# A hybrid diffusion layer on one core: block inverses in rectangles, fillers around the choice of rows, and three output tiles added on chip

## The chip, the cores and the metric

The kernel runs on one core of one Trainium2 chip. Its engines are TensorE (PE; its weight loads are PEld), VectorE (DVE), ScalarE (ACT), GpSimd (POOL) and SyncE (SP), which issues most DMAs; SPq and POOLq are the queues of issues. The metric is the device time of one execution in microseconds (us). Three runs took 1364.81, 1365.34 and 1366.64, median 1365.34.

## The reference

One layer in float32 on 1024 latent tokens and 256 context tokens of width 1024.

```
h = modulate(rms_norm(x)); conv features q, k, v, x, B, C     # one input projection, short conv
o = gated DeltaNet of q, k, v   (4 heads of 128, both directions, context first)
y = Mamba-2 SSD of x, B, C      (8 heads of 64, both directions)
x = x + gate * rms_norm(concat(norm(o), norm(y)) @ w_out)
aff = softmax(h2 @ router_w); gate, idx = top_k(aff.T, 128)   # 16 experts, 128 rows each
ye = (silu(xs @ w_gate) * (xs @ w_up)) @ w_down * gate        # xs = h2[idx]
out = x + gate2 * rms_norm(zeros.at[idx].add(ye))
```

DeltaNet needs, per chunk and head, the inverse of a triangular matrix I + L.

## The kernel before, in words

The program is written by hand, one instruction stream for each engine, with semaphores between them. The order in a stream is the order of the code, and an engine that waits holds everything behind it. It has these stages: modulation and input projection; convolutions; the scan; output projection with the second norm and the router logits; choice of rows; 16 experts; the final sum.

**Scan.** A chunk is a tile of 128 tokens, and there are 8 latent and 2 context tiles (NT = 10). The 20 steps alternate between direction 0 (forward) and direction 1 (backward). The triangular matrices are inverted in blocks of 32 (BL, NB = 4 blocks): the 32 x 32 diagonal blocks are solved ahead for all tiles on VectorE and written to DRAM (`xy_dram`, X and its transposed counterpart Y; `batch_out` near line 1636); in the scan, `load_xy` (line 813) fetches them onto the diagonals of X and Y. AT is the strictly triangular rest, loaded by `load_at` and multiplied by the decay in `block_a`. Then per step, all for four heads at once: `block_w` W = AT X, `block_vy` W Y, `block_p` Y <- Y - WY, `block_vp` W Y = Q, `block_vq` W Q, `block_y` Y <- Y + WQ, and Y is the inverse used by `solve`. The products go to a PSUM bank of the direction (bA: ps0, ps1), ScalarE copies W and Q out (`evac`). TensorE's order in a step is fixed by the loop at line 516: the products of the next step's inverse stand between those of the step's own state. `per_head` (line 416) issues four 128 x 128 products; each float32 product is two instructions in the trace. SP's loop at line 868 loads AT, X and Y, then gates, masks, qk and kt for two steps ahead, and stores the step's output.

**After the scan** (line 985 on): SP loads the first tile, stores the last but one scan output, loads the two halves of `w_out`, then the second tile, then stores the last scan output. VectorE waits for all scan stores (`scan_stored`, line 1412) before the second tile's first pass (line 1345).

**Choice of rows** (lines 1437 to 1467): 16 rounds of max, max_index and match_replace on VectorE find 128 rows per expert, TensorE turns the lists (lines 1134, 1137), GpSimd gathers the rows.

**Experts** (lines 1139 to 1199): gate and up product, SwiGLU, down product (line 1175) into banks ps4 and ps5, scaling (line 1482), scatter-add into `y_dram`. The last two experts' rows aren't scattered: their rows are gathered from `y_dram`, summed, normed, added to gathered rows of x2, and written last by two row scatters (line 1560), one after the other. Where the last two experts share a row, the product with `same` (line 1192) adds one's result to the other's.

**End** (lines 1041 to 1046, 1485 to 1504, 1553): SP loads eight tiles of `y_dram` into `yt`, ScalarE makes each tile's root, VectorE scales it, GpSimd adds it to `out` by an accumulating DMA (`added`).

`hold(bank, n)` (line 399) issues n products of 256 columns whose result nobody reads.

## Time and profile before

| what | value |
|---|---|
| median of three runs | 1365.34 us |
| the profiled execution | 1367.46 us |
| its span, first to last instruction | 1365.7 us |
| busy PE, PEld, DVE, ACT, POOL | 1234.1, 720.3, 761.6, 433.8, 220.8 us |
| mean granted clock of TensorE | 0.958 |
| chain of waits by engine | PE 73%, DVE 9%, DMA 9%, issue 3%, SPq 3%, ACT 2% |

The busy time of an engine counts over the whole span, whatever limits a stage; the chain of waits is followed back from the last instruction. The scan lies at about 550 to 762 us, the output projection up to 930, the choice of rows up to 979, the experts up to 1344. The granted clock has two levels, 1.2 GHz (0.50) and 2.4 GHz (1.00).

### The profile page before, as it was taken

How to read it: one execution, taken by the hardware profiler on the slowest of the kernel's cores; microseconds unless marked ns; L12 is line 12 of the kernel's file. 1: busy time of each engine (PE TensorE's matmuls, PEld its weight loads, DVE VectorE, ACT ScalarE, POOL GpSimd, SP SyncE). 2: the span in 40 equal slices, each digit the busy share in tenths (PEclk: the TensorE clock that was granted, in tenths of full speed). 3: DMA queues.
4: the chain of work that ended last, by engine and by line, in shares of the span. 5: the costliest groups of instructions: out<-in, count | busy, mean ns of one | idle time of the engine just before them, and what ended most of it. 6: DMA issues, size and time to landing. Idle time of an engine off the chain costs nothing.

```text
span 1365.7 us, 14721 instructions
## 1 busy us (share of the span) xinstructions
PE 1234.1 (90%) x5454; PEld 720.3 (53%) x5454; DVE 761.6 (56%) x1111; ACT 433.8 (32%) x1107; POOL 220.8 (16%) x206
## 2 busy tenths in 40 slices
PE   4999999999999999889999779981399999999993
PEld 3555555455455555789999534441144444444441
DVE  5299889887927777488788456647500101010024
ACT  5333242313111113577777335531011010110122
POOL 0300000010000021266566000000101101010112
PEclk9999999999999999999999989995599999999996
DMA  9823454552152441567766734528289999999967
GB/s 364 278 77 103 130 154 141 144 168 87 39 169 50 108 83 42 141 173 211 228 202 191 278 138 185 185 78 298 101 313 338 337 338 330 343 322 353 320 227 163
DMA packets 207533, 270.71 MB, mean 198 GB/s; under 512 B 75053, under 2 KB 124198, under 8 KB 207462
## 3 DMA queue, kind: packets, MB, share of 16 engines
q1 hardware_dynamic: 187118, 210.97, 47.7%
q0 software_dynamic: 14272, 52.43, 12.8%
q10 hardware_dynamic: 6072, 6.35, 1.3%
q8 instruction: 44, 0.72, 0.2%
q14 instruction: 27, 0.22, 0.1%
HBM read 217.75 MB, written 51.97 MB: 197 GB/s over the span
## 4 chain that ended last, share of the span: by engine, by line
PE 73%; DVE 9%; DMA 9%; issue 3%; SPq 3%; ACT 2%; POOL 0%; POOLq 0%; ACTq 0%; DVEq 0%
PE ps L1948 23%; PE ps L1156 13%; PE ps L1116 8%; PE ps L418 7%; PE ps L1175 6%; DVE arena L2315 3%; DMA y_dram<-arena 2%; DMA tok_dram<-arena 2%; DMA arena<-ada_w 1%; PE ps L1847 1%; PE ps L502 1%; PE ps L475 1%; PE ps L476 1%; PE ps L1145 1%; DMA out<-arena 1%
## 5 line engine op out<-in xcount | busy, mean ns | idle before, releaser
L1948 PE MATMUL ps<-arena 128*128 128x512 f32 (+1 forms) x1072 | 423.6, 553 | 0.0
L1948 PEld LDWEIGHTS ps<-arena 128*128 128x128 f32 x1072 | 201.3, 190 | 199.7 <-issue 194.6
L1156 PE MATMUL ps<-arena 128*128 128x512 f32 x512 | 227.0, 596 | 1.4 <-ACT arena L1298 1.4
L2315 DVE SCALAR_TENSOR_TENSOR arena<-arena,taps 128x1024 f32<-128x1024 f32 x160 | 207.3, 1296 | 5.5
L1156 PEld LDWEIGHTS ps<-arena 128*128 128x128 f32 x512 | 96.5, 191 | 117.0 <-issue 115.0
L418 PE MATMUL ps<-arena 128*128 128x128 f32 x1080 | 132.2, 277 | 10.0 <-DVE arena L637 4.3
L1473 DVE TENSOR_TENSOR arena<-arena,ps 128x512 f32<-128x512 f32 x16 | 11.0, 688 | 224.1 <-PE ps L1156 224.1
L418 PEld LDWEIGHTS ps<-arena 128*128 128x128 f32 x1080 | 127.2, 192 | 16.1 <-DVE arena L637 5.2
L1116 PE MATMUL ps<-arena 128*128 128x512 f32 x256 | 117.2, 606 | 0.7 <-DMA arena<-w_out 0.7
L1175 PE MATMUL ps<-arena 128*128 128x512 f32 x256 | 113.4, 596 | 0.0
L1175 PEld LDWEIGHTS ps<-arena 128*128 128x128 f32 x256 | 48.0, 192 | 55.6 <-issue 55.6
L1116 PEld LDWEIGHTS ps<-arena 128*128 128x128 f32 x256 | 47.4, 193 | 52.2 <-issue 51.3
L1318 ACT ACTIVATE arena<-ps 128x512 f32<-128x512 f32 x16 | 9.6, 598 | 198.9 <-PE ps L1156 198.9
L1546 POOL DMA_INDIRECT y_dram<-arena x14 | 22.3, 1593 | 290.5 <-DVE arena L1483 290.5
L2130 ACT ACTIVATE arena<-arena,vcols 128x1280 f32<-128x1280 f32 (+1 forms) x20 | 25.9, 1297 | 136.3 <-DVE arena L2315 136.1
L1298 ACT ACTIVATE arena<-ps 128x512 f32<-128x512 f32 x32 | 19.0, 594 | 144.2 <-PE ps L1145 144.2
L1482 DVE TENSOR_SCALAR arena<-ps,arena 128x512 f32<-128x512 f32 x15 | 11.3, 750 | 91.7 <-PE ps L1175 91.7
L2331 DVE SCALAR_TENSOR_TENSOR arena<-arena,silu_c 128x256 f32<-128x256 f32 x112 | 56.1, 501 | 4.0
L1753 POOL DMA_DIRECT2D arena<-ada_w x16 | 14.4, 902 | 260.8 <-DVE arena L2331 218.1
L581 ACT ACTIVATE arena<-ps 128x512 f32<-128x512 f32 x60 | 35.5, 592 | 51.9 <-PE ps L418 51.4
L763 POOL TENSOR_TENSOR arena<-arena,gates 128x1280 f32<-128x1280 f32 x4 | 9.7, 2426 | 205.3 <-DVE arena L2315 185.4
L2304 DVE TENSOR_SCALAR arena<-arena,taps 128x256 f32<-128x256 f32 x14 | 6.6, 469 | 64.4 <-ACT arena L2024 24.4
(326 smaller groups left out, 1554.8 us busy)
## 6 DMA issues: line engine op xcount, KB each, us to landing
arena<-exp_w_gate SPq DMA_DIRECT2D x16, 2048.0 KB, 11.4
arena<-exp_w_up SPq DMA_DIRECT2D x16, 2048.0 KB, 9.4
arena<-exp_w_down SPq DMA_DIRECT2D x16, 2048.0 KB, 10.9
arena<-ada_w POOLq DMA_DIRECT2D x16, 1024.0 KB, 7.5
arena<-w_in SPq DMA_DIRECT2D x28, 512.0 KB, 4.6
arena<-ada_w SPq DMA_DIRECT2D x4, 2048.0 KB, 19.8
arena<-x SPq DMA_DIRECT2D x16, 512.0 KB, 7.1
arena<-g_dram SPq DMA_DIRECT2D x16, 512.0 KB, 6.3
```

The costliest lines, as they stand in the source:

```text
L418: last = mm(out[:, h * P:(h + 1) * P], lhsT[:, h, :], rhs[:, h, :], start=True, stop=True)
L581: a(flat(dst), src[:], ACT.Copy).then_inc(sem(name), 1)
L1116: last = mm(ps[2 + 2 * s + h][:], mixT[s][:, k, :], wo[:, k, h * 512:(h + 1) * 512], start=(k == 0), stop=(k == KD - 1))
L1156: last = mm(ps[gu_bank[s] + j][:], xsT[s][:, k, :], ew[s][j][:, k, :], start=(k == 0), stop=(k == KD - 1))
L1175: last = mm(ps[4 + h][:], hidT[s][:, k, :], ew[s][2][:, k, h * 512:(h + 1) * 512], start=(k == 0), stop=(k == KF - 1))
L1298: a(xsT[e % 2][:, 4 * h:4 * h + 4, :], heads(ps[0][:]), ACT.Copy).then_inc(sem("xsT"), 1)
L1546: p.indirect_dma_start(y_dram, bass.IndirectOffsetOnAxis(ap=idxT[:, e:e + 1], axis=0), ye[e % 2], None, compute_op=ALU.add).then_inc(sem(" ...
L1753: pool.dma_start(lring[b % 2], ada_k[:, :, NAB * 512 + b * LB:NAB * 512 + (b + 1) * LB])\
L1948: last = mm(ps[3 * (m % 2) + gi][:, 0:w], wring[(m + 1) % NW][:, k, :], hT[:, k, o:o + w], start=(k == 0), stop=(k == KD - 1))
L2130: ins = a(dst, cacc[n_conv(mm) % 2][:, 0:w], ACT.Silu, bias=bcol)
L2315: ins = v.scalar_tensor_tensor(accg, cin_l[ci % 2][:, j // 3:j // 3 + GR, j % 3:j % 3 + GW], tp[:, j:j + 1], accg, ALU.mult, ALU.add)
L2331: ins = v.scalar_tensor_tensor(out, blk[:, k, :], silu_c[:, k, 0:1], out, ALU.mult, ALU.add)
```

## The change

1. The second tile's loads are issued between the two halves of `w_out`.
2. Eight fillers are issued on TensorE in the 14th round of the choice of rows (a small cast on VectorE releases them), and nine after the lists are turned.
3. Only the rectangles of W, Q and Y that aren't zero, or aren't known already, are computed, copied and added; the part of W that is read and not written (direction 1) is cleared once by GpSimd. X and Y lie side by side in `xy_dram` and come in four loads.
4. Of the eight output tiles five are still added by accumulating DMAs; for three VectorE adds x2 and SP stores the tile. `yt` moves to the memory of an expert's weights, since x2 is kept. The last expert's turning moves into the down product before it; its own down product goes to another bank (`down_bank`), ahead of the product with `same`. ScalarE scales the last but one expert's result.

TensorE in a latent step of the scan, direction 1's own step with direction 0's next inverse; ps0 is direction 0's bank for the inverse, ps1 that of direction 1, rows are weights' columns (output rows) x streamed columns. Before:

```order
L418 MATMUL ps1<-arena 128x128 x4
L418 MATMUL ps2<-arena 128x128 x4
L512 MATMUL ps6<-arena 128x256 x2
L418 MATMUL ps1<-arena 128x128 x4
L418 MATMUL ps3<-arena 128x128 x4
L418 MATMUL ps0<-arena 128x128 x4
L491 MATMUL ps7<-arena 128x256 x2
```

The same place now:

```order
L448 MATMUL ps1<-arena 96x64 x4
L429 MATMUL ps2<-arena 128x128 x4
L532 MATMUL ps6<-arena 128x256 x2
L448 MATMUL ps1<-arena 64x64 x4
L429 MATMUL ps3<-arena 128x128 x4
L448 MATMUL ps0<-arena 128x128 x4
L511 MATMUL ps7<-arena 128x256 x2
```

Nothing changes place; the products for Q (first row) and the last one (fourth row) have become smaller.

TensorE from the last up product to the end (down products at L1175 and L1216, turnings of the hidden rows at L1164 and L1201, the product with `same` at L1192 and L1238). Before:

```order
L1164 MATMUL ps<-ident,arena 128x128 x4
L1156 MATMUL ps<-arena 128x512 x8
L1175 MATMUL ps<-arena 128x512 x8
L1164 MATMUL ps<-ident,arena 128x128 x4
L1192 MATMUL ps<-arena 128x512 x2
L1175 MATMUL ps<-arena 128x512 x8
```

The same place now:

```order
L1201 MATMUL ps<-ident,arena 128x128 x4
L1193 MATMUL ps<-arena 128x512 x8
L1216 MATMUL ps<-arena 128x512 x4
L1201 MATMUL ps<-ident,arena 128x128 x4
L1216 MATMUL ps<-arena 128x512 x12
L1238 MATMUL ps<-arena 128x512 x2
```

The last turning stands inside the down product before it, and the product with `same` has gone to the end.

SP after the scan, from the last but one scan store to the last. Before:

```order
L1007 DMA arena<-w_out 128x8x512 x2
L999 DMA arena<-scan_dram 128x1024 x2
L999 DMA arena<-z_dram 128x512
L999 DMA arena<-zt_dram 128x4x128
L1002 DMA arena<-x 128x1024
L896 DMA scan_dram<-arena 128x1024
```

The same place now:

```order
L1034 DMA arena<-w_out 128x8x512
L1026 DMA arena<-scan_dram 128x1024 x2
L1026 DMA arena<-z_dram 128x512
L1026 DMA arena<-zt_dram 128x4x128
L1029 DMA arena<-x 128x1024
L1034 DMA arena<-w_out 128x8x512
L918 DMA scan_dram<-arena 128x1024
```

The second half of `w_out` has gone behind the second tile's loads; the store is still last.

```diff
 tok_dram = dram("tok_dram", (DN_H + 1, NT * P, P))
-xy_dram = dram("xy_dram", (2, 2, NT, DN_H, NB, BL * BL))
+xy_dram = dram("xy_dram", (2, NT, 2, DN_H, NB, BL * BL))
...
 DN, SM = slice(0, DN_H), slice(DN_H, GD)
+HI, TOP = slice(P // 2, P), slice(0, P - BL)
+A_R = ((TOP, slice(BL, P)), (slice(0, P), TOP))
+W_R = ((slice(0, P), slice(0, P)), (TOP, slice(BL, P)))
+Q_R = ((TOP, HI), (TOP, slice(0, P // 2)))
+Y_R = ((slice(0, P // 2), HI), (HI, slice(0, P // 2)))
+def region(ap, rc):
+    return ap[rc[0], :, rc[1]]
...
 
+    def in_region(d, rc, lhsT, rhs, k=slice(0, P)):
+        rows, cc = rc
+        for h in range(DN_H):
+            last = mm(heads(bA[d][:])[rows, h, cc], lhsT[k, h, rows], rhs[k, h, cc], start=True, stop=True)
+        return last
...
         pe.wait_ge(sem("s_at"), turn(d, n + 1))
-        pe.wait_ge(sem(f"ld_xy{d}"), 128 * (n + 1))
+        pe.wait_ge(sem(f"ld_xy{d}"), 64 * (n + 1))
...
             pe.wait_ge(sem("s_py"), part(2, (d, n - 1), 2))
-        per_head(bA[d], AT[d], Xd[d]).then_inc(sem("s_blk"), 1)
+        in_region(d, W_R[d], AT[d], Xd[d]).then_inc(sem("s_blk"), 1)
...
         d, n = step
+        if step == (1, 0):
+            pe.wait_ge(sem("zero"), 6 + DN_H)
         pe.wait_ge(sem("s_wq"), part(2, step, 1))
-        per_head(bA[d], W[d], Yd[d]).then_inc(sem("s_blk"), 1)
+        in_region(d, (slice(0, P), slice(0, P)), W[d], Yd[d], W_R[d][0]).then_inc(sem("s_blk"), 1)
...
         pe.wait_ge(sem("s_py"), part(2, step, 1))
-        per_head(bA[d], W[d], Y[d]).then_inc(sem("s_blk"), 1)
+        in_region(d, Q_R[d], W[d], Y[d], W_R[d][0]).then_inc(sem("s_blk"), 1)
...
         pe.wait_ge(sem("s_wq"), part(2, step, 2))
-        per_head(bA[d], W[d], Q[d]).then_inc(sem("s_blk"), 1)
+        in_region(d, Y_R[d], W[d], Q[d], TOP).then_inc(sem("s_blk"), 1)
...
         act.wait_ge(sem(after[0]), after[1])
-        a(flat(dst), src[:], ACT.Copy).then_inc(sem(name), 1)
+        a(dst, src, ACT.Copy).then_inc(sem(name), 1)
...
             d, n = nxt
-            evac(bA[d], W[d], nxt, ("s_blk", part(4, nxt, 1)), "s_wq")
+            evac(region(heads(bA[d][:]), W_R[d]), region(W[d], W_R[d]), nxt, ("s_blk", part(4, nxt, 1)), "s_wq")
...
             d, n = own
-            evac(bB[d], U[d], own, ("s_xr", turn(d, n + 1)), "s_u")
+            evac(heads(bB[d][:]), U[d], own, ("s_xr", turn(d, n + 1)), "s_u")
...
             d, n = nxt
-            evac(bA[d], Q[d], nxt, ("s_blk", part(4, nxt, 3)), "s_wq")
+            evac(region(heads(bA[d][:]), Q_R[d]), region(Q[d], Q_R[d]), nxt, ("s_blk", part(4, nxt, 3)), "s_wq")
...
         dve.wait_ge(sem("s_ee"), turn(d, n + 1))
-        v.tensor_tensor(AT[d], AT[d], e_of(step), ALU.mult).then_inc(sem("s_at"), 1)
+        at_ = region(AT[d], A_R[d])
+        v.tensor_tensor(at_, at_, region(e_of(step), A_R[d]), ALU.mult).then_inc(sem("s_at"), 1)
...
         dve.wait_ge(sem("s_blk"), part(4, step, 4))
-        v.tensor_tensor(Y[d], Y[d], heads(bA[d][:]), ALU.add).then_inc(sem("s_py"), 1)
+        y_ = region(Y[d], Y_R[d])
+        v.tensor_tensor(y_, y_, region(heads(bA[d][:]), Y_R[d]), ALU.add).then_inc(sem("s_py"), 1)
...
     pool.wait_ge(sem("w_used"), NM + 1)
+    p.memset(W[1][:, :, 0:BL], 0.0).then_inc(sem("zero"), 1)
...
             sp_.wait_ge(sem("s_py"), part(2, (d, n - 1), 1))
-        for dst, x_ in ((Xd[d], 0), (Yd[d], 1)):
-            xy = xy_dram[d, x_, t].rearrange("h b (j i) -> b j h i", i=BL)
-            for b in range(NB):
-                rows = slice(BL * b, BL * (b + 1))
-                sp_.dma_start(dst[rows, :, rows], xy[b]).then_inc(sem(f"ld_xy{d}"), 16)
+        src = xy_dram[d, t].rearrange("x h b (j i) -> b j (x h) i", i=BL)
+        for b in range(NB):
+            rows = slice(BL * b, BL * (b + 1))
+            sp_.dma_start(XY[d][rows, :, rows], src[b]).then_inc(sem(f"ld_xy{d}"), 16)
...
 
+def down_bank(e):
+    return gu_bank[EL % 2] if e == E_N - 1 else 4
...
 EL = E_N - LE
-yt = x2
+yt = arena[:, 0:NL * D].rearrange("p (t n) -> p t n", t=NL)
+assert NL * D == 2 * KD * F and EL % 2 == 0
...
 assert NX == 4 and EL % NX == 2
-N_FIRST = 3
+N_ACC = 5
+RANK = [0, 1, 2, 3, NL] + list(range(4, NL)) + [NL + 1]
...
             .then_inc(sem(f"wo_in{h}"), 16)
-    load(1)
+        if h == 0:
+            load(1)
...
     sp_.wait_ge(sem("y_sc"), 16 * EL)
-    sp_.wait_ge(sem("x2_out"), 16 * NL)
+    sp_.wait_ge(sem("gu"), 2 * EL + 2)
...
         sp_.dma_start(yt[:, t, :], y_t[t]).then_inc(sem(f"tile_in{t // 2}"), 16)
-    sp_.wait_ge(sem("out"), 16 * NL)
+    for i in range(LE):
+        sp_.wait_ge(sem(f"xs_in{i}"), 16 * (E_N // NX + 1))
+    for t in range(N_ACC, NL):
+        sp_.wait_ge(sem("fin"), t + 1)
+        sp_.dma_start(out_t[t], yt[:, t, :]).then_inc(sem("out_full"), 16)
+    sp_.wait_ge(sem("out"), 16 * N_ACC)
+    sp_.wait_ge(sem("out_full"), 16 * (NL - N_ACC))
...
 
+    pe.wait_ge(sem("lcopy"), NL + 1)
+    hold(ps[3], 8)
...
     tr(ps[1][:, 0:P], pick[:, 1, E_N - 1:E_N].to_broadcast([P, P]), ident[:]).then_inc(sem("affps"), 1)
+    hold(ps[3], 9)
...
         pe.wait_ge(sem(f"d_in{s}"), 16 * (e // 2 + 1))
-        if e >= 1:
+        if e == E_N - 1:
+            pe.wait_ge(sem("hid"), EL + 1)
+        elif e >= 1:
...
         for h in range(2):
+            if e == EL and h == 1:
+                hid_transposed(E_N - 1)
             for k in range(KF):
-                last = mm(ps[4 + h][:], hidT[s][:, k, :], ew[s][2][:, k, h * 512:(h + 1) * 512],
+                last = mm(ps[down_bank(e) + h][:], hidT[s][:, k, :], ew[s][2][:, k, h * 512:(h + 1) * 512],
...
             xs_half(e + 2, 0)
-        if e >= 0:
+        if 0 <= e < E_N - 1:
             hid_transposed(e)
-        if e == E_N - 1:
-            pe.wait_ge(sem("ye"), EL + 1)
-            for h in range(2):
-                last = mm(ps[gu_bank[EL % 2] + h][:], same, ye[EL % 2][:, h * 512:(h + 1) * 512], start=True, stop=True)
-            last.then_inc(sem("affps"), 1)
...
             down(e)
+    pe.wait_ge(sem("ye"), EL + 1)
+    for h in range(2):
+        last = mm(ps[4 + h][:], same, ye[EL % 2][:, h * 512:(h + 1) * 512], start=True, stop=True)
+    last.then_inc(sem("affps"), 1)
...
             xs_copy(e + 1, 1)
-    for t in range(N_FIRST, NL):
-        tile_root(t)
-    for i in range(LE):
+    tile_root(0)
+    tile_root(1)
+    act.wait_ge(sem("down"), EL + 1)
+    act.wait_ge(sem("y_sc"), 16 * (EL - 1))
+    for h in range(2):
+        last = a(ye[EL % 2][:, h * 512:(h + 1) * 512], ps[4 + h][:], ACT.Copy, scale=gateT[:, EL:EL + 1])
+    last.then_inc(sem("ye"), 1)
+    def row_root(i):
...
         root_of(NL + i, yr[i])
+    tile_root(2)
+    tile_root(3)
+    row_root(0)
+    for t in range(4, NL):
+        tile_root(t)
+    row_root(1)
...
         link(v.max(topv[:, c], affT))
+        if r == CAP // 8 - 3:
+            v.tensor_copy(topf[:, 0:8], topi[:, 0:8]).then_inc(sem("lcopy"), 1)
...
             v.tensor_tensor(hid[s], hid[s], ps[gu_bank[s] + 1][:], ALU.mult).then_inc(sem("hid"), 1)
-        if e == E_N - 1:
-            for t in range(N_FIRST):
-                scaled(t, yt[:, t, :]).then_inc(sem("fin"), 1)
-        if 1 <= e < E_N:
+        if 1 <= e < E_N - 1:
...
 
-    dve.wait_ge(sem("ye"), E_N - 1)
+    def row_done(i):
+        link(scaled(NL + i, yr[i]))
+        dve.wait_ge(sem(f"xs_in{EL % NX - 2 + i}"), 16 * (E_N // NX + 1))
+        v.tensor_tensor(yr[i], yr[i], x2r[i], ALU.add).then_inc(sem("fin"), 1)
+    scaled(0, yt[:, 0, :]).then_inc(sem("fin"), 1)
+    scaled(1, yt[:, 1, :]).then_inc(sem("fin"), 1)
+    dve.wait_ge(sem("ye"), EL + 1)
...
     v.tensor_tensor(yr[0], yr[0], ye[EL % 2], ALU.add).then_inc(sem("rows"), 1)
-    dve.wait_ge(sem("affps"), 4)
+    for t in range(2, N_ACC):
+        scaled(t, yt[:, t, :]).then_inc(sem("fin"), 1)
+    dve.wait_ge(sem("down"), E_N)
...
         hs_ = slice(h * 512, (h + 1) * 512)
-        ins = v.tensor_tensor(yr[1][:, hs_], yr[1][:, hs_], ps[gu_bank[EL % 2] + h][:], ALU.add)
+        ins = v.scalar_tensor_tensor(yr[1][:, hs_], ps[down_bank(E_N - 1) + h][:], gateT[:, E_N - 1:E_N], yr[1][:, hs_],
+                                     ALU.mult, ALU.add)
     link(ins)
-    for t in range(N_FIRST, NL):
-        scaled(t, yt[:, t, :]).then_inc(sem("fin"), 1)
-    dve.wait_ge(sem("down"), E_N)
+    dve.wait_ge(sem("affps"), 4)
...
         hs_ = slice(h * 512, (h + 1) * 512)
-        ins = v.scalar_tensor_tensor(yr[1][:, hs_], ps[4 + h][:], gateT[:, E_N - 1:E_N], yr[1][:, hs_], ALU.mult, ALU.add)
+        ins = v.tensor_tensor(yr[1][:, hs_], yr[1][:, hs_], ps[4 + h][:], ALU.add)
     ins.then_inc(sem("rows"), 1)
+    for t in range(N_ACC, NL):
+        link(scaled(t, yt[:, t, :]))
+        v.tensor_tensor(yt[:, t, :], yt[:, t, :], x2[:, t, :], ALU.add).then_inc(sem("fin"), 1)
     for i in range(LE):
-        link(scaled(NL + i, yr[i]))
-        dve.wait_ge(sem(f"xs_in{EL % NX - 2 + i}"), 16 * (E_N // NX + 1))
-        v.tensor_tensor(yr[i], yr[i], x2r[i], ALU.add).then_inc(sem("fin"), 1)
+        row_done(i)
...
         pool.wait_ge(sem(f"xs_in{i}"), 16 * (E_N // NX + 1))
-    for t in range(NL):
+    for t in range(N_ACC):
         added(t)
-    pool.wait_ge(sem("out"), 16 * NL)
+    pool.wait_ge(sem("out"), 16 * N_ACC)
+    pool.wait_ge(sem("out_full"), 16 * (NL - N_ACC))
...
             for x_, lat, ctx_ in ((0, x_lat, x_ctx), (1, yo_f[:, d], yo_f[pp, 2])):
-                sp_.dma_start(xy_dram[d, x_, 0:NL].rearrange("t h b f -> (t h b) f"), lat).then_inc(sem("xy_out"), 16)
-                sp_.dma_start(xy_dram[d, x_, NL:NT].rearrange("t h b f -> (t h b) f"), ctx_).then_inc(sem("xy_out"), 16)
+                sp_.dma_start(xy_dram[d, 0:NL, x_].rearrange("t h b f -> t (h b) f"), lat).then_inc(sem("xy_out"), 16)
+                sp_.dma_start(xy_dram[d, NL:NT, x_].rearrange("t h b f -> t (h b) f"), ctx_).then_inc(sem("xy_out"), 16)
```

## Rows read from the trace of the kernel before

**Rows 1.** Us, share and counts of each engine's busy time, mean clock (windows)
```profile
600.00:750.00 150.00, 149.17 (x1499) 142.19 (x1500) 125.39 (x206) 117.07 (x373) 90.10 (x66) 1.00 0.68 203
```

**Rows 2.** Timeline of TensorE in one latent step: start us, us, engine, line, instructions
```profile
700.10 2.84 PE L418 MATMUL ps<-arena 128*128 128x128 f32 x24
...
702.78 1.03 PE L491 MATMUL ps<-arena 128*128 128x256 f32 x4
...
703.64 1.95 PE L418 MATMUL ps<-arena 128*128 128x128 f32 x16
...
705.52 1.15 PE L502 MATMUL ps<-arena 128*64 128x64 f32 x32
...
706.61 0.49 PE L475 MATMUL ps<-arena 128*128 128x128 f32 x2
...
711.15 0.50 PE L418 MATMUL ps<-arena 128*128 128x128 f32 x3
```

**Rows 3.** Groups by line and form, whole span: busy us, mean ns of one
```profile
L418 PEld LDWEIGHTS ps<-arena 128*128 128x128 f32 x1080 | 127.2, 192 | 16.1 <-DVE arena L637 5.2 <-issue 4.8 <-POOL arena L734 2.4
...
L502 PEld LDWEIGHTS ps<-arena 128*64 128x64 f32 x512 | 16.3, 138 | 3.1 <-issue 1.6
...
L1800 PE MATMUL ps<-arena 128*128 128x2 f32 x32 | 3.8, 249 | 0.0
```

**Rows 4.** Timeline of TensorE, transposes with 32 columns of weights
```profile
934.48 1.04 PE L1129 MATMUL ps<-ident,arena 128*32 128x128 f32 x4 [2.14 <-DVE arena L1435]
```

**Rows 5.** Timeline of SP's issues, one latent step
```profile
704.60 4.73 SPq L822 DMA_DIRECT2D arena<-xy_dram  x8
```

**Rows 6.** Waits, 600 to 750: us in total, times, longest
```profile
SPq L896 <- ACT arena L607: 19.7, 14, 2.7
...
DVE arena L669 <- POOL arena L742: 10.6, 11, 1.2
```

**Rows 7.** Timeline, first latent step
```profile
583.53 1.52 POOL L748 TENSOR_TENSOR arena<-arena 128x512 f32<-128x512 f32 x1 [9.39 <-DMA arena<-qk_dram]
...
588.21 2.05 PE L418 MATMUL ps<-arena 128*128 128x128 f32 x16 [2.19 <-POOL arena L734]
```

**Rows 8.** Waits, 750 to 825
```profile
DVE arena L1345 <- DMA scan_dram<-arena: 11.5, 1, 11.5
```

**Rows 9.** Timeline around the choice of rows
```profile
965.79 0.68 DVE L1440 MAX8 arena<-arena 32x8 f32<-32x512 f32 x1
...
972.38 0.63 PE L1134 MATMUL ps<-ident,arena 32*128 32x32 f32 x4 [36.87 <-DVE arena L1446]
...
978.85 1.11 PE L1145 MATMUL ps<-ident,arena 128*128 128x128 f32 x4 [3.98 <-DMA arena<-h_dram,arena]
...
982.45 8.91 PE L1156 MATMUL ps<-arena 128*128 128x512 f32 x16 [0.69 <-ACT arena L1298]
```

**Rows 10.** Busy time and granted clock (seventh number) as the experts begin (windows)
```profile
986.00:987.00 1.00, 1.00 (x4) 0.49 (x3) 0.00 (x0) 0.00 (x0) 0.00 (x0) 0.96 0.00 0
```

**Rows 11.** Timeline of the end
```profile
1320.88 7.03 PE L1175 MATMUL ps<-arena 128*128 128x512 f32 x16
...
1322.44 1.06 ACT L1302 ACTIVATE arena<-arena 128x1024 f32<-128x1024 f32 x1 [7.57 <-DMA arena<-y_dram]
...
1325.42 1.28 DVE L1463 SCALAR_TENSOR_TENSOR arena<-arena,rstd 128x1024 f32<-128x1024 f32 x1
...
1326.82 1.29 DVE L1463 SCALAR_TENSOR_TENSOR arena<-arena,rstd 128x1024 f32<-128x1024 f32 x1
...
1349.92 1.22 DVE L1504 TENSOR_TENSOR arena<-arena 128x1024 f32<-128x1024 f32 x1
...
1355.25 1.02 POOL L1560 DMA_INDIRECT out<-arena  x1 [9.58 <-DMA out<-arena]
```

**Rows 12.** Chain of waits, end: start us, us, engine
```profile
1344.82 10.16 DMA out<-arena
```

**Rows 13.** DMA issues, 754 to 830: KB each, median us to landing
```profile
out<-arena POOLq DMA_DIRECT2D x1, 512.0 KB, 4.7
```

More of the change, by code:

```diff
@@ L407, in pe_first @@
             pe.wait_ge(sem("s_at"), 1)
-            pe.wait_ge(sem("ld_xy0"), 128)
+            pe.wait_ge(sem("ld_xy0"), 64)
             for h in range(DN_H):
```

8 lines of the change are left out of this document (3 added, 5 removed).

## The prediction

> **What bounds the kernel now.** I read the shares of the page first, then the chain of waits, then the busy time by stretch, and last the timelines of the places that the change touches. The page shows TensorE at 90% of the span, but that is a mean over stages, so each stage needs its own view. In the latent steps of the scan TensorE has work in 149.2 of 150 us, VectorE in 125.4, ScalarE in 117.1, GpSimd in 90.1 [rows 1]: TensorE sets the step, and VectorE is not far behind. Around the choice of rows the chain runs over VectorE's 16 rounds, while TensorE is idle and its clock low. In the experts TensorE streams without a gap at 2.4 GHz, and the change leaves that alone. At the end the chain leaves TensorE: the last accumulating store takes 10.16 us to land [rows 12], and only then do the two row scatters start [rows 11].
>
> The profiled execution took 1367.46 us (span 1365.7, and 1.8 around it), 2.1 above the median of 1365.34. All terms below are differences inside that execution; I take them off the median.
>
> **The scan.** A step has seven groups of four float32 matmuls, each two instructions, and 24 of these start in 2.68 us (700.10 to 702.78), 0.112 us each [rows 2]. What does a narrower one cost? Loading weights takes 192 ns for 128 columns and 138 for 64 [rows 3]: 0.84 ns per column, 0.108 us for 128, which is nearly the whole price. And 32 instructions that stream only 2 columns past 128 columns of weights still take 3.8 us, 0.119 each [rows 3]. So the price follows the weights' columns (the rows of the result), and a narrow right side saves nothing alone. The rest, 0.004, I keep: 96 columns give 0.085 us, 64 give 0.058.
>
> W keeps its size in the first direction and has 96 x 96 in the second: 8 x (0.112 - 0.085) = 0.21 us saved there. Its product with Y's start keeps 128 columns of weights: nothing. Q has 96 rows in both directions: 0.21. The last product has 64 rows: 8 x (0.112 - 0.058) = 0.43.
>
> That last group is as wide as the weights of the chunk product of line 502, so TensorE may change its arrangement before and after it. The 16 instructions ahead of line 502 need 703.64 to 705.52, 1.88 us instead of 16 x 0.112 = 1.79: 0.09 going in. Its 32 take 1.09 us (705.52 to 706.61), where 16 pairs at 0.054 would need 0.86: at most 0.23 coming out [rows 2]. I charge 0.21 of these 0.32, so the last product saves 0.22 net (bounds 0.11 and 0.43). The Trainium skill, "TensorEngine Tiling (Array Packing)", Key Properties, says that a change of the tiling mode, not just of the tile, drains TensorE; the rows agree in kind, and by the rule at the full 0.32 the sum would lose 20 x 0.11 = 2.2 us.
>
> So a step loses 0.43 us in the first direction and 0.64 in the second; ten of each give 10.7 us. TensorE is dense, so this counts if nothing else holds the step. The smaller passes on ScalarE and VectorE (Q, W, the mask product, Y) come off engines that have cover; I cost them at nothing. GpSimd's added clearing of 32 columns of W comes before the scan, behind a longer clearing, where TensorE does not yet need it: nothing.
>
> Eight loads of X and Y take SP 4.73 us of a step [rows 5], 0.59 each; if a load of twice the pieces costs the same, four save 2.4 us, if twice as much, nothing. SP itself is no bound in the steady steps: it waits there 19.7 us in 14 steps for ScalarE [rows 6]. But what it issues behind X and Y comes earlier. At the first latent step TensorE waits 2.19 us for GpSimd's scaled keys, and GpSimd had waited 9.39 us for the qk load [rows 7], which is queued behind three steps' X and Y. Earlier by up to 3 x 2.4 us it no longer delays TensorE: 2.2 us (bounds 0 and 2.2). Next late there is VectorE, which is why I take no more. Scan: 10.7 + 2.2 = 12.9 us.
>
> **The second tile's loads between the weight halves.** The second tile's first pass on VectorE waits 11.5 us, for the last scan store [rows 8], not for its own loads. That store stays last in the queue behind the same 6 MB. The second weight half now comes later, but TensorE needs it only after that pass. Value 0, bounds -1 and +1 (the order within one queue).
>
> **Fillers around the choice of rows.** Eight fillers are 16 instructions of 256 columns; such a one costs 0.215 us at full clock (702.78 to 703.64, four [rows 2]) and twice that at half. They start after the 14th round's maximum, at 965.79 + 0.68 plus a small cast, near 966.7, so they end between 970.1 and 973.6; the choice ends at 972.38 [rows 9]. Cost 0 to 1.2 us; I take 0, since the granted clock came to its upper level within 986 to 987 (0.96 on the mean) while the first gate matmuls streamed from 982.45 [rows 9, 10], and the fillers stream as densely. The added cast (below 0.2) is paid by the turning of line 1134 (0.63 us at 1.2 GHz) at the better clock. The nine after it take 18 x 0.215 = 3.9 us at full clock, from about 974.9 to 978.8, just ahead of the gathered rows at 978.85 [rows 9]. Then two sets of transposes of 1.11 us halve, 1.1 us together, and the first gate product takes 7.03 like the later ones [rows 11] instead of 8.91: 1.9. Together 3.0 us (bounds: a loss of 4.8, below, and a gain of 3.3).
>
> **The end.** TensorE no longer waits for the last but one expert's scaled result before its last product, so it is done about 7 us earlier; that alone moves nothing, since stores follow. Now the queue of VectorE counts. Its first scaling (1325.42) came 2.98 us after ScalarE's first square (1322.44) [rows 11]. That square now stands behind the copy of the last expert's turned rows: half of a product of 7.03 from 1320.88, four transposes of 0.11, and a copy with its two handovers, (982.45 - 978.85 - 2 x 1.11) / 2 = 0.69 [rows 9, 11], so 1325.5, and the first scaling starts at 1328.4. From there VectorE does eight tiles at 1.40 (1325.42 to 1326.82), one row sum of 1.22, two passes over PSUM (1.3 each, an estimate from the 1.28 of a scaling), three adds of 1.22, and two rows of 1.40 + 1.22 [rows 11]: 23.9 us, and I allow 1.3 us for roots that ScalarE has not ready (the fifth tile's stands behind a row's). It ends at 1353.6, after 1351.1 before; its last full tile is ready two rows earlier, at 1348.4. A plain store of 512 KB took 4.7 us [rows 13]: 1353.1, and the first scatter starts near 1353.4 instead of 1355.25 [rows 11]. The five accumulating stores, ready by 1338, land before that even at 10.16 us. Gain 1.8 us (bounds -2.7, if the plain store takes over 9, and +3.5).
>
> **Sum.** 12.9 + 0 + 3.0 + 1.8 = 17.7 us; 1365.3 - 17.7 = 1347.6.
>
> **Rivals.**
> - No price for the arrangement: the last product saves 0.43, 20 x 0.21 = 4.2 us more, 1343.4. For it: the exit's 0.23 may be the pairs' own time. Against: the 0.09 on entry is there.
> - The streamed columns set the price. Then Q saves 0.43 and not 0.21, and with the full 0.43 of the last product that is 8.6 us more: 1339.0. Against it stand the 0.119 us at 2 columns. The Trainium skill, "TensorE: Matmul & The Clock Gate", Back-to-back issue gap, has a table by free size with 134 cycles at 128 and about 60 up to 64, which alone would halve Q; rows 3 disagree for float32 with 128 columns of weights.
> - VectorE and GpSimd hold the latent steps: VectorE waits 10.6 us in 11 steps for GpSimd's decayed state [rows 6] and is busy 125.4 of 150 [rows 1]. If GpSimd's loads come no earlier, TensorE's gain turns into waiting; only the four context steps gain, 2.1 us: 2.1 + 3.0 + 1.8 = 6.9, 1358.4. Against: the loads ahead of it shrink by more than the step.
> - Cold fillers: if the clock stays at 1.2 GHz, the eight cost 1.2, the nine end 3.6 us late, and the 3.0 are not won: 7.8 us, 1355.4. Against: they stream densely.
> - Slower: the narrow weights are not loaded under the running product. Then Q costs 0.081 + 0.053 = 0.134 per instruction, W in the second direction 0.161, the last product 0.107 with the 0.32 on top: per step 0.18 + 0.20 (half of 0.39) + 0.28 = 0.66 lost where 0.53 was won, 24 us off the forecast: 1371. From about 0.35 lost per step it outweighs the rest. Against it: four transposes with 32 columns of weights in one place start 0.21 us apart ((1.04 - 0.42) / 3, one lasting 0.42) at 1.2 GHz [rows 4], which is 256 cycles of streaming with nothing added.
>
> **How the numbers follow.** Forecast 0.56, no price 0.17, streamed columns 0.06, VectorE and GpSimd 0.12, cold fillers 0.04, slower 0.05. The range from 1339 to 1358.5 leaves out the slower case and what lies beyond the edges of the others, under 2 in 10. A measurement of this kernel tells 0.2% (2.7 us) from no change. Faster by more than that has 0.91: all cases but the slower one, less 0.04 for partial gains that meet a bad end of the tail; within 0.2% 0.04; slower 0.05.
>
> **What would show it.** The latent step should fall from 11.05 us (700.10 to 711.15 [rows 2]) to about 10.5, the first direction's less than the second's, with Q's instructions 0.085 apart and the last product's 0.058 plus a gap at both ends. TensorE's wait for GpSimd at the first latent step should be gone, SP's X and Y take 2.4 us per step. The second tile's first pass should still wait for the scan store. The granted clock should be 2.4 GHz when the gathered rows arrive, the first gate product 7.0 us. VectorE should end last but for the stores, the first row scatter come 1.8 us sooner relative to the last gate product. I am wrong if the step stays near 11, or if the tail's plain stores land later than 1355 on before's scale.

## The result, and the profile after

The changed kernel takes 1358.75 us (median of 5, 1358.37 to 1361.46), the kernel before 1366.64 in the same series (1364.81 to 1370.25): ratio 0.9946, 95% interval 0.9926 to 0.9966. It is faster, by 7.9 us and not by 17.7; 1358.75 lies just above the range that was given. The profiled execution has a span of 1356.6 us, 9.1 under before's 1365.7.

I cut both spans at the same five events, four of TensorE's timeline and the first row scatter:

| stretch | before, us | after, us | gain | forecast |
|---|---|---|---|---|
| start to the first product that uses W (549.13; 553.21) | 549.13 | 553.21 | -4.08 | 0 |
| from there to the fillers behind the scan (761.60; 756.48) | 212.47 | 203.27 | 9.20 | 12.9 |
| to the routing transposes (934.48; 929.25) | 172.88 | 172.77 | 0.11 | 0 |
| to the transposes behind the first gate product (991.21; 985.35) | 56.73 | 56.10 | 0.63 | 3.0 |
| to the first row scatter (1355.25; 1345.95) | 364.04 | 360.60 | 3.44 | 1.8 |
| to the end (1365.7; 1356.6) | 10.45 | 10.65 | -0.20 | 0 |

The first line is the surprise: the loss lies 150 us ahead of the scan, in the input projection, of which the prediction said nothing. TensorE's timeline there, of the changed kernel (start us, us, engine, line, instructions, in brackets the idle time before and what ended it):

```profile
399.39 1.04 PE L1969 MATMUL ps<-ident,arena 128*128 128x128 f32 x8
405.55 105.75 PE L2007 MATMUL ps<-arena 128*128 128x512 f32 x288 [5.12 <-DMA arena<-w_in]
```

and of the kernel before, where the same matmuls follow without a gap:

```profile
401.19 1.04 PE L1910 MATMUL ps<-ident,arena 128*128 128x128 f32 x8
402.06 103.29 PE L1948 MATMUL ps<-arena 128*128 128x512 f32 x288
```

TensorE waits 5.12 us for a block of projection weights, and the pause costs more: the 288 matmuls that begin here take 105.75 us instead of 103.29, and the granted clock is at its lower level as they start. The table's 4.08 is what is left of it: from these transposes to the first product that uses W the changed kernel needs 153.82 us and the kernel before 147.94, 5.88 less, but this execution had come to them 1.80 us earlier, as seven of the fourteen profiles kept here do, whatever their edit (about 399.5, six others 401). Changed kernel, stretches of 2 us with TensorE's busy time, clock (third number from the right), DMA share and GB/s:

```profile
402.00:404.00 2.00, 0.00 (x0) 0.88 0.72 222
404.00:406.00 2.00, 0.45 (x1) 0.50 0.92 246
406.00:408.00 2.00, 2.00 (x3) 0.50 1.14 330
```

Why is the block late? It was issued at 385.19, before at 384.39 (KB, us from issue to landing; before, then after):

```profile
arena<-w_in SPq DMA_DIRECT2D x1, 512.0 KB, 6.9
arena<-w_in SPq DMA_DIRECT2D x1, 512.0 KB, 20.3
```

Ahead of it in SP's queue stand the eight stores of X and Y to HBM. The change has laid that buffer out anew, tiles outermost, so that one load can fetch X and Y together; so the stores were changed as well, from "(t h b) f" to "t (h b) f". The share of the 16 DMA engines that are busy (second last number), before:

```profile
380.00:382.00 2.00, 1.00 0.99 281
386.00:388.00 2.00, 1.00 0.95 214
396.00:398.00 2.00, 1.00 0.00 0
```

and after:

```profile
380.00:382.00 2.00, 1.00 0.46 135
382.00:384.00 2.00, 1.00 0.51 197
396.00:398.00 2.00, 1.00 0.13 51
398.00:400.00 2.00, 1.00 0.13 39
```

Half of 16 engines is 8, the count of latent tiles; 0.13 of 16 is 2, the count of context tiles. The same bytes take longer, and leave a tail on two engines up to 400. The Trainium skill, "DMA: Bandwidth & Descriptors", Why a DMA increments its semaphore by 16 and not by 1, states it: such a DMA runs on the largest number of engines, up to 16, that divides the slowest dimension of both sides. By that rule 8 and 2; the trace agrees.

In the scan itself TensorE is as dense as before (the row that answers to [rows 1]):

```profile
600.00:750.00 150.00, 149.04 (x1566) 138.23 (x1566) 134.13 (x208) 117.07 (x385) 101.94 (x69) 1.00 0.67 209
```

VectorE is now busy 134 of 150 us, not 125, though with 208 instructions instead of 206: single passes have become longer (the product with the mask over 512 elements 1.33 us on the mean, before 0.75; lines 633 and 613). Nothing shows that this holds TensorE, and why they are longer stays open.

Twelve steps between chunk products took 133.19 us before (616.64 to 749.83), 128.21 after (617.25 to 745.46): 11.10 and 10.68 us each.

```profile
616.64 1.15 PE L502 MATMUL ps<-arena 128*64 128x64 f32 x32
749.83 1.15 PE L502 MATMUL ps<-arena 128*64 128x64 f32 x32
617.25 1.15 PE L522 MATMUL ps<-arena 128*64 128x64 f32 x32
745.46 1.15 PE L522 MATMUL ps<-arena 128*64 128x64 f32 x32
```

The products of one step, to be read by the distance of their starts, as [rows 2]:

```profile
695.09 0.81 PE L448 MATMUL ps<-arena 128*96 128x64 f32 x8
695.75 1.11 PE L429 MATMUL ps<-arena 128*128 128x128 f32 x8
696.69 1.03 PE L532 MATMUL ps<-arena 128*128 128x256 f32 x4
697.65 0.68 PE L448 MATMUL ps<-arena 96*64 96x64 f32 x8
698.26 1.16 PE L429 MATMUL ps<-arena 128*128 128x128 f32 x8
699.25 0.84 PE L448 MATMUL ps<-arena 128*96 128x96 f32 x8
699.93 1.06 PE L511 MATMUL ps<-arena 128*128 128x256 f32 x4
```

A full group of eight stands 0.89 us before the next (a third of the 2.68 of [rows 2]). Q with 96 columns of weights and 64 streamed ones takes 0.66 (and the group after it 0.94), W with 96 and 96 takes 0.68: the columns of the weights set the price, not the streamed ones (128 columns of weights with only 64 streamed ones still take 0.84 in x3 below). The last product with 64 takes 0.61, and costs on both sides: the group ahead takes 0.96 (0.87 in x3 below, where this product has 96 or 128 rows), the one behind 0.99 instead of 0.89.

Around the choice of rows the fillers do lift the clock, but it falls again behind the transposes of the first rows, where TensorE idles for half of 2.68 us (974.00 to 976.68, two waits of 0.69), and is at 1.2 GHz as the first gate product begins (clock: third number from the right):

```profile
974.00 0.66 PE L1182 MATMUL ps<-ident,arena 128*128 128x128 f32 x4 [0.26 <-DMA arena<-h_dram,arena]
975.34 0.66 PE L1182 MATMUL ps<-ident,arena 128*128 128x128 f32 x4 [0.69 <-ACT arena L1338]
976.68 8.83 PE L1193 MATMUL ps<-arena 128*128 128x512 f32 x16 [0.69 <-ACT arena L1338]
```

```profile
976.00:977.00 1.00, 0.32 (x1) 0.98 0.99 340
977.00:978.00 1.00, 1.00 (x2) 0.50 0.87 344
```

At the end the first scatter [rows 11] is no longer held by an accumulating store. The profile puts its wait down to VectorE's addition of its row, which ends at 1345.10; the last plain store (issued at 1342.47, 2.6 us to landing) lands at the same time:

```profile
1345.95 1.43 POOL L1619 DMA_INDIRECT out<-arena  x1 [12.96 <-DVE arena L1537]
```

### The profile page after: what moved, and what is told of

It reads as the page before. It is cut to its first block, busy times and chain, and to the rows that moved or that the text cites. A ratio compares the mean times of both kernels' runs of the same rounds, so it can differ in the third digit from the quotient of the medians.

```text
span 1356.6 us, 14715 instructions
## 1 busy us (share of the span) xinstructions
PE 1233.9 (91%) x5488; PEld 717.2 (53%) x5488; DVE 765.7 (56%) x1113; ACT 429.7 (32%) x1109; POOL 225.3 (17%) x204
## 4 chain that ended last, share of the span: by engine, by line
PE 78%; DVE 11%; DMA 5%; SPq 2%; ACT 2%; issue 1%; POOLq 0%; ACTq 0%; DVEq 0%
PE ps L2007 23%; PE ps L1193 16%; PE ps L1216 8%; PE ps L1150 8%; PE ps L448 5%; PE ps L429 4%; DMA arena<-ada_w 2%; DVE arena L2445 2%; DVE arena L2374 2%; DVE arena L2443 2%; DMA arena<-w_in 1%; PE ps L1906 1%; PE ps L522 1%; PE ps L495 1%; DMA scan_dram<-arena 1%
## 5 line engine op out<-in xcount | busy, mean ns | idle before, releaser
L2007 PEld LDWEIGHTS ps<-arena 128*128 128x128 f32 x1072 | 202.2, 191 | 205.5 <-issue 195.2
L1193 PEld LDWEIGHTS ps<-arena 128*128 128x128 f32 x512 | 96.7, 192 | 116.6 <-issue 114.8
L1216 PE MATMUL ps<-arena 128*128 128x512 f32 x256 | 112.5, 593 | 0.0
L448 PE MATMUL ps<-arena 128*128 128x128 f32 (+5 forms) x632 | 72.6, 261 | 6.8 <-DVE arena L658 3.9
L1216 PEld LDWEIGHTS ps<-arena 128*128 128x128 f32 x256 | 47.6, 191 | 54.0 <-issue 54.0
L1150 PEld LDWEIGHTS ps<-arena 128*128 128x128 f32 x256 | 47.4, 193 | 52.3 <-issue 50.8
L448 PEld LDWEIGHTS ps<-arena 128*128 128x128 f32 (+4 forms) x632 | 65.2, 174 | 14.6 <-issue 7.8
L1356 ACT ACTIVATE arena<-ps 128x512 f32<-128x512 f32 x16 | 9.6, 597 | 198.8 <-PE ps L1193 198.8
L1338 ACT ACTIVATE arena<-ps 128x512 f32<-128x512 f32 x32 | 19.0, 595 | 143.6 <-PE ps L1182 143.6
L429 PE MATMUL ps<-arena 128*128 128x128 f32 x448 | 63.2, 285 | 0.2 <-DVE arena L669 0.2
L429 PEld LDWEIGHTS ps<-arena 128*128 128x128 f32 x448 | 56.3, 194 | 3.1 <-issue 1.1
L633 DVE TENSOR_TENSOR arena<-arena,neg_mask 128x512 f32<-128x512 f32 (+1 forms) x36 | 46.5, 1294 | 1.1 <-DMA arena<-g_dram 1.1
```

The source lines that it names most:

```text
L429: last = mm(out[:, h * P:(h + 1) * P], lhsT[:, h, :], rhs[:, h, :], start=True, stop=True)
L448: last = mm(heads(bA[d][:])[rows, h, cc], lhsT[k, h, rows], rhs[k, h, cc], start=True, stop=True)
L633: return nc.vector.tensor_tensor(out, out, bh(neg_mask[:, d, :], n), ALU.add)
L1150: last = mm(ps[2 + 2 * s + h][:], mixT[s][:, k, :], wo[:, k, h * 512:(h + 1) * 512], start=(k == 0), stop=(k == KD - 1))
L1193: last = mm(ps[gu_bank[s] + j][:], xsT[s][:, k, :], ew[s][j][:, k, :], start=(k == 0), stop=(k == KD - 1))
L1216: last = mm(ps[down_bank(e) + h][:], hidT[s][:, k, :], ew[s][2][:, k, h * 512:(h + 1) * 512], start=(k == 0), stop=(k == KF - 1))
```

## The experiments

Each kernel was timed in several rounds against the kernel before; x1 to x4 ran on one chip, the second run of the change and x5 to x7 on another, x8 to x11 on a third. The median of before lay between 1366.64 and 1368.09 on all of them. "Median" below is of the kernel itself.

**x1, the old path of X and Y** (layout, eight stores, eight loads):

```
-    xy_dram = dram("xy_dram", (2, NT, 2, DN_H, NB, BL * BL))
+    xy_dram = dram("xy_dram", (2, 2, NT, DN_H, NB, BL * BL))
...
-    sp_.dma_start(xy_dram[d, 0:NL, x_].rearrange("t h b f -> t (h b) f"), lat).then_inc(sem("xy_out"), 16)
...
+    sp_.dma_start(xy_dram[d, x_, 0:NL].rearrange("t h b f -> (t h b) f"), lat).then_inc(sem("xy_out"), 16)
...
```

> The changed kernel with the layout of X and Y in HBM, their eight stores and the eight loads per step as before the change; all else as changed. Theory (the stores): with the tiles as outermost dimension the stores keep only 8 and then 2 of 16 DMA engines busy (share 0.46 to 0.59 from 378 to 386, 0.13 from 396 to 400, where before it was 0.95 to 1.15 and then nothing), the fifth-next weight block of the input projection lands late behind them, TensorE waits 5.12 us at 405.55 and then runs 2.46 us longer at the low clock. With the old stores share near 1 for some 14 us, no wait there, about 5.9 us won up to the scan; eight loads may give back 0 to 2.2 us at the first latent step: 1352.8 to 1355. Rival (that weight block was late by chance, or for another reason than the stores): 1358.7 to 1361.

Median 1357.72, ratio 0.9927 (0.991 to 0.9944), not the 1352.8 to 1355 expected. The wait for the weights is gone and the share is back:

```profile
380.00:382.00 2.00, 1.00 1.00 293
396.00:398.00 2.00, 1.00 0.00 0
```

But the time did not follow, since the eight loads bring back the wait of the first latent step, larger than in [rows 7]:

```profile
587.46 1.16 PE L429 MATMUL ps<-arena 128*128 128x128 f32 x8 [2.78 <-POOL arena L756]
```

It reaches the scan 4.36 us earlier than the changed kernel (548.85) and needs 43.37 us from there to the first chunk product, where x2 needs 39.32. Its twelve later steps take 10.81 us each, the changed kernel's 10.68. So the stores are the cause of the late weights (x2 and x6 below alter nothing but the stores, and the wait shrinks or goes), and the four loads are worth some 4 us up to the first chunk product and 1.6 in the twelve steps, more than forecast.

**x2, the context stores cut by tile** (16 rows outermost in each; the latent ones stay):

```
-    sp_.dma_start(xy_dram[d, NL:NT, x_].rearrange("t h b f -> t (h b) f"), ctx_).then_inc(sem("xy_out"), 16)
+    for t in range(NC):
+        rows = slice(t * DN_H * NB, (t + 1) * DN_H * NB)
+        sp_.dma_start(xy_dram[d, NL + t, x_].rearrange("h b f -> (h b) f"), ctx_[rows]).then_inc(sem("xy_out"), 16)
...
```

> The changed kernel with each context store of X and Y cut in two, one per tile (16 rows of 4 KB each), so that 12 stores stand where 8 stood. Theory (engines follow the outermost dimension of the store): the share of 0.13 goes, the latent stores still show about 0.5; the weight block lands some 5 us earlier, TensorE's wait of 5.12 us shrinks below 1 us: about 1353.5. Rival (the latent stores on 8 engines are what delays it): the wait stays at 2 to 5 us, 1356 to 1358.7. Rival (not the stores): 1358.7.

Median 1353.12, ratio 0.9887 (0.9867 to 0.9906). The share no longer sinks to 0.13, the wait is 1.77 us, not quite under 1:

```profile
396.00:398.00 2.00, 1.00 0.68 154
402.32 17.88 PE L2009 MATMUL ps<-arena 128*128 128x512 f32 x49 [1.77 <-DMA arena<-w_in]
```

(The first line is the stretch, the second TensorE's timeline.) So the two-engine tail made most of the delay; that the eight-engine stores made the rest fits x1, where both are gone and no wait is left.

**x3, the last product on more rows:** 96 in the first direction, 128 in the second, where 64 are read.

```
+    YP = (TOP, slice(0, P))
...
-    in_region(d, Y_R[d], W[d], Q[d], TOP).then_inc(sem("s_blk"), 1)
+    in_region(d, (YP[d], Y_R[d][1]), W[d], Q[d], TOP).then_inc(sem("s_blk"), 1)
```

> The changed kernel with the last product of the block inverse on more rows of the result than are read: 96 in the first direction, 128 in the second, where the changed kernel has 64. Theory (arriving at 64-row weights and leaving them costs 0.10 us each time): first direction 0.61 + 0.20 becomes 0.66 + 0.05, 0.10 saved per step, second direction 0.81 becomes 0.90, 0.09 lost; ten steps of each cancel: 1358.6. Rival (no such price, the rows alone count and the gaps have another cause): 0.05 lost in the first, 0.28 in the second direction, 3.3 us in all: 1362.

The spacing came as the theory had it. First direction, then second:

```profile
695.17 1.03 PE L534 MATMUL ps<-arena 128*128 128x256 f32 x4
696.04 0.82 PE L450 MATMUL ps<-arena 96*96 96x64 f32 x8
696.69 1.11 PE L431 MATMUL ps<-arena 128*128 128x128 f32 x8
697.64 0.84 PE L450 MATMUL ps<-arena 128*96 128x96 f32 x8
...
706.34 1.03 PE L534 MATMUL ps<-arena 128*128 128x256 f32 x4
707.20 1.00 PE L450 MATMUL ps<-arena 96*128 96x64 f32 x8
708.04 1.11 PE L431 MATMUL ps<-arena 128*128 128x128 f32 x8
708.99 1.06 PE L450 MATMUL ps<-arena 128*128 128x128 f32 x8
```

From the start of the group ahead to that of the second group behind: 2.47 us with 96 rows, 2.65 with 128, 2.56 with the 64 of the changed kernel (696.69 to 699.25). 96 rows win 0.09 per step over 64, 128 lose 0.09. The median of ten runs, 1362.72 (1356.65 to 1369.52, ratio 0.9953 to 0.9989), is some 4 us above what the rows give; the profiled run was the fastest of them, and what the others lost stays open.

**x4, fillers between the first transposes:**

```
+    def fill(n):
...
     xs_half(0, 0)
+    fill(2 * P)
+    fill(P)
     xs_half(0, 1)
+    fill(2 * P)
+    fill(P)
```

> The changed kernel with one filler of 256 columns and one of 128 (0.65 us together at 2.4 GHz) behind each of the two sets of transposes of the first expert's rows, where TensorE waits 0.69 us for ScalarE. Theory (the clock falls at 976.98, in the first gate product, because the transposes before it leave TensorE a third idle): the clock stays at 2.4 GHz, the product takes 7.0 us and not 8.83: 1357.0. Rival (the fall has another cause, the 18 fillers just before do not carry over the transposes whatever stands between them): the product still takes 8.8 us, 1358.7 to 1359.2.

Median 1359.73 (ratio 0.9912 to 0.9942): no gain in the time, whose runs lie between 1355.28 and 1364.83. In the trace the clock stays, and the product takes 6.97 us to the next instruction, not 8.67:

```profile
983.80 0.82 PE L1222 MATMUL ps<-cum_mask,ident 128*128 128x256 f32 x4
984.65 7.13 PE L1193 MATMUL ps<-arena 128*128 128x512 f32 x16
991.62 0.60 PE L1182 MATMUL ps<-ident,arena 128*128 128x128 f32 x4
```

The same run lost more elsewhere: the scan's first steps ran at 1.2 GHz, 45.53 us to the first chunk product. Is that the change, or chance? The change was run again.

**The change once more, unaltered.**

> The changed kernel once more, unaltered, for what comes back and what does not. Theory: TensorE's wait of some 5 us for the weight block at about 405 comes again (it is made by the stores), and the stretch at the low clock behind it; that the first context steps of the scan ran at 1.2 GHz (first W to the first chunk product 42.1 us, where two later runs show 39.3) does not come again: scan 200.5 to 201.5 us from the first W to the fillers behind it, instead of 203.3. Rival (both are by chance): neither comes. Rival (both belong to the change): both come. Time 1357 to 1362.

Median 1358.84, ratio 0.993 (0.9912 to 0.9948). The wait came again (5.26 us), and so did the slow start of the scan (42.51 us to the first chunk product, the changed kernel's first profile has 42.14):

```profile
405.79 6.47 PE L2007 MATMUL ps<-arena 128*128 128x512 f32 x9 [5.26 <-DMA arena<-w_in]
```

The slow start is not the work of one edit, but neither of pure chance. Of the eight profiles with a wait of 5 us for the weights seven show it (all but x3); of the five without that wait and without fillers at that place (before, x1, x2, x6, x7) one does. TensorE waits 1.9 us just ahead of that place in all of these. Whether the early wait sets the later fall of the clock, I can't show.

**x5, full products in the scan** (regions all 128 x 128, the clearing of W left out, the four loads kept):

```
-    W_R = ((slice(0, P), slice(0, P)), (TOP, slice(BL, P)))
...
+    ALL = (slice(0, P), slice(0, P))
+    A_R = W_R = Q_R = Y_R = (ALL, ALL)
```

> The changed kernel with the scan's block inverse on full 128 x 128 products and full passes of ScalarE and VectorE, as before the change; the four loads and all else as changed. Theory (the rectangles are worth what their instruction spacing shows: 0.37 to 0.42 us per latent step and nothing but that): the step is 11.05 to 11.1 us, where the changed kernel has 10.68; the context steps, which wait for handovers and not for TensorE, lose some 1 us together, the first latent step keeps its gain from the loads; 6 to 7 us slower than the changed kernel on the same chip: 1365 to 1367. Rival (the smaller passes on ScalarE and VectorE matter as well, or the four loads make the gain): step other than 11.1, time within 3 us of the changed kernel or over 10 us above it.

Median 1367.16, ratio 0.9998 (0.9982 to 1.0015), 8.3 us above the change on the same chip, a little over the 6 to 7 expected. In the profile the mean of twelve steps is 11.19 us against 10.68 in both profiles of the change, but three of the twelve are 0.5 to 0.7 us longer than the rest (11.04), where TensorE idles ahead of a chunk product without a wait that the profile names. Without these 1.8 us, which nothing ties to the edit, the profile's scan is 6.5 us longer than in the change's second one. So the rectangles are worth 6.5 to 8.3 of the forecast 10.7 us.

**x6, the stores two weight blocks later:**

```
-    if m == M_Z0 + 7:
+    if m == M_Z0 + 9:
         batch_out()
```

> The changed kernel with the eight stores of X and Y issued two weight blocks later in SP's order; nothing else. Theory (the stores are slow, and their harm is that a weight block of the input projection stands behind them while the ring of four blocks is nearly used up): the stores still show shares of about 0.5 and 0.13, but the ring is full when they start, TensorE waits for no weight block, the scan starts 5 to 6 us earlier than in the changed kernel: 1351.5 to 1354. Rival (the slow stores delay something else that is then waited for, the token stores or loads in the same queue): a new wait of TensorE before 560, 1356 to 1360.

Median 1352.37, ratio 0.9882 (0.9857 to 0.9908), 6.5 us under the change on the same chip. The stores are as slow, but the weights that TensorE needs stand ahead of them; it streams through, and the scan starts at 549.11:

```profile
401.19 1.04 PE L1969 MATMUL ps<-ident,arena 128*128 128x128 f32 x8
402.07 18.21 PE L2007 MATMUL ps<-arena 128*128 128x512 f32 x50
...
549.11 1.13 PE L448 MATMUL ps<-arena 128*128 128x128 f32 x8 [1.93 <-ACT arena L601]
```

**x7, the four edits together** (x6, 96 rows in the first direction only, seven fillers instead of eight, the fillers of x4).

> The changed kernel with four edits: the stores two weight blocks later, 96 rows of the last product in the first direction (64 remain in the second), seven fillers instead of eight in the first set, and fillers of 0.65 us behind each set of the first expert's transposes. By the theories: 5.9 for the stores, 0.9 for ten steps at 0.09, 0.4 for one filler less in front of the turning, 1.7 for the first gate product: 8.9 us less than the changed kernel, 1350. Rivals: the clock falls with seven fillers (then the 1.7 is lost, 1352); the late stores bring a new wait (1355).

Median 1349.60, ratio 0.9863 (0.984 to 0.9885): as expected, and the lowest median so far, though its interval overlaps those of x2 and x6.

**x8, fillers at the scan's start as well:**

```
     block_vy(nxt)
+    if s < 3:
+        hold(ps[5], 1)
...
     pe.wait_ge(sem("pfree"), NM)
+    hold(ps[5], 4)
```

> The four edits together (late stores, 96 rows in the first direction, seven fillers, fillers behind the first transposes) and fillers at the scan's start: four before the products that follow the first W, one behind each of the first four products with Y's start, where TensorE waits for ScalarE and VectorE. Theory (TensorE half idle at the end of the head, 3.1 of 5 us busy, lets the clock fall in about half of the runs, and the first context steps then take 45 us up to the first chunk product instead of 39.3): the clock stays, that stretch is 39 to 40 us in the profile, median 2 to 3 us under the four edits' 1349.6: 1347. Rival (the fall has another cause, or the fillers stand in the way): 45 us as before, or 40.5 and more; 1349.5 to 1351.

Median 1349.28, ratio 0.9884 (0.9864 to 0.9903), not to be told from x7. The clock kept its upper level at the scan's start in the profile, but one profile proves little there, and TensorE then waits 0.98 us for GpSimd instead: 41.35 us to the first chunk product, above the 39 to 40 expected. The runs lie closer (1348.51 to 1351.66, x7 1346.02 to 1357.2), on another chip. Inconclusive.

**x9, all eight tiles stored accumulating:**

```
-    N_ACC = 5
+    N_ACC = 8
...
```

> The changed kernel with all eight tiles of the result stored accumulating, none added on chip; the order of VectorE and ScalarE as changed, three adds of 1.23 us less on VectorE. Theory (the tail's gain comes from the last full tile not going through an accumulating store of 10 us): VectorE ends some 3.7 us earlier, but the last accumulating store, issued near 1339, lands near 1349 and the first scatter waits for it: 3 us later than 1345.95; 1362. Rival (the gain comes from the earlier end of TensorE and VectorE): the first scatter at or before 1346: 1356 to 1359.

Median 1362.52, ratio 0.997 (0.9953 to 0.9986); 3.2 us above x11, the nearest to the change on that chip, with intervals that overlap. The trace is clearer. The scatter waits for the store again, though VectorE had ended at 1349.06:

```profile
1344.05 0.85 POOL L1585 DMA_DIRECT2D out<-arena  x1 [0.54 <-DVE arena L1511]
1354.28 1.01 POOL L1613 DMA_INDIRECT out<-arena  x1 [9.38 <-DMA out<-arena]
```

From the end of the first gate product to the first scatter it needs 363.83 us, the change 360.60, before 364.04. So the tail's gain comes with the plain stores; that VectorE ends earlier wins nothing by itself. The 9.96 us of the last accumulating store (10.16 in the kernel before) are in part a queue: the last three, issued 1.4 us apart, take 7.8, 8.9 and 10.0 us to land.

**x10, no fillers around the choice** (both sets out, the cast stays).

> The changed kernel without both sets of fillers around the choice of rows (the cast stays). Theory (they win the halved transposes, 1.1 us, lose 0.5 where the first set ends behind VectorE's choice, and win nothing at the first gate product): from the router to the turning 37.9 instead of 38.4 us, from the turning to the first gate product 10.1 instead of 9.0, the product 8.7; 0.6 us slower: 1359.5. Rival (as forecast, 3 us): 1362.

Median 1362.56, ratio 0.9969 (0.9948 to 0.9989). By the trace the choice takes 38.06 us (38.46 with fillers), from the turning to the gate product 10.12 (8.97), the product 8.70 (8.67): 0.8 us in all, as the theory had it. By the medians it is 3.3 us above x11, with intervals that overlap. The product is not always slow with fillers: in two of nine profiles without the edit of x4 (x5, x9) it took 7.0 us. Between 0.8 and 3 us, not settled further.

**x11, the second tile's loads back behind both halves.**

> The changed kernel with the second tile's loads back behind both halves of the output weights. Theory (worth nothing, since VectorE's first pass waits for the last scan store, which is last in the queue either way): that wait 11.5 to 12.1 us and TensorE's 13.3 us as before, from the fillers behind the scan to the router 171 to 173 us, 1358.5. Rival (the new order costs or wins by the order in the queue): over 1 us in that stretch.

Median 1359.29 (ratio 0.9936 to 0.9973), the stretch to the routing transposes 172.10 us against 172.77 and 171.70 in the change. VectorE still waits for the scan store:

```profile
DVE arena L1394 <- DMA scan_dram<-arena: 11.0, 1, 11.0
```

The order of these loads is worth nothing that these runs can tell.

## Why the prediction was wrong, step by step

- **What failed: the paragraph on X and Y counted four loads and forgot the eight stores.** It costed "eight loads of X and Y" on SP, and not the layout that makes four possible, though the diff shows both lines. The stores begin 157 us ahead of the first of these loads (376.29 against 533.45), on 8 and 2 engines instead of 16, and what waits is a weight block that the change does not touch. Cost: 5.9 us in the trace (153.82 against 147.94 above), from the wait of 5.12 and the low clock behind it; 6.5 by the medians of x6 and the change, which may hold a part of the slow start below. Without this the change would have been worth about 14 us, inside the range. None of the rivals held it; the nearest, VectorE and GpSimd holding the latent steps, gave the right time by the wrong mechanism, and its step of near 11 us is refuted by 10.68.
- **Rectangles, 10.7 forecast, 6.5 to 8.3 found.** Price by the columns of the weights: right at 96 columns (Q 0.19 of 0.21 won, W 0.21 of 0.21). The last product: 0.10 instead of 0.22. The charge for the arrangement was right, 0.09 ahead and 0.10 behind against 0.21 in all; wrong was the price inside, 0.076 us per instruction (0.61 / 8) and not 0.058 from the loading time of [rows 3]. The Trainium skill, "TensorEngine Tiling (Array Packing)", Key Properties (a change of mode drains the engine), fits: the price stands on both sides of this group, and with 96 rows (x3) only 0.06 are left, behind it. That it is this drain, no run shows.
- **Loads, 2.2 forecast:** right in kind, about 4 by x1 up to the first chunk product. SP's four mostly take 2.07 us. Wrong was that SP's loads do not matter in the steady steps: with eight of them a step takes 10.81 and not 10.68 (x1, one profile).
- **Slow start of the scan:** not foreseen, about 3 us in both profiles of the change; its cause is open, see above.
- **Loads between the weight halves, 0:** right (x11).
- **Fillers, 3.0 forecast, 0.63 in the trace.** Right: the transposes halve (1.11 to 0.66) with the clock at its upper level when the rows arrive. Wrong: "the first gate product takes 7.03". I took the clock for safe once it was up, and passed over two waits of 0.69 us that I had used for another sum. Half a microsecond more went where the eight fillers, nearly all at 1.2 GHz (0.50 up to 966, 0.64 in the next microsecond), took 6.28 us and ended behind the choice; my bound had allowed it.
- **Tail, 1.8 forecast, 3.4 found.** VectorE ended at 1347.75; the forecast 1353.6, less the 5.85 by which the down product came earlier (1320.88 to 1315.03), says the same. The last full tile was ready at 1342.45, forecast 1342.55 on that scale. Only the store was faster than the 4.7 us of [rows 13]: 2.6 us, so that it landed as the row's own addition ended. It is still in the chain: in x1 to x4 and x6 it took 2.7 to 3.7 us and released the scatter, as here in x2, where the addition had ended 1.8 us before the scatter:

```profile
1337.51 1.71 POOL L1619 DMA_INDIRECT out<-arena  x1 [13.94 <-DMA out<-arena]
```


## What to carry to other kernels

Where a change lays out a buffer anew, follow every transfer that touches it, the writers as well as the readers, and look at what is queued behind them; read the outermost dimension of both sides of a store first, since it sets how many DMA engines work. A fast clock must be carried to the first instruction that needs it: with two pauses of 0.69 us between the fillers and the product it was lost in seven of nine profiles, with fillers in the pauses in none of three. Where a transfer can't be made faster, its place in the queue is free to choose: two blocks later took the wait away as the old layout did, and kept the four loads.
